# Weight slabs 0 and 1 side by side over the tiles of x, and the first head norms one slab later

## The edit

SyncE issues the loads of slab 1 right behind those of slab 0, after the first and second tile of x. ScalarE, VectorE and GpSimd split the pieces of both slabs in turn. TensorE runs a tile's three matmuls of slab 0 and then those of slab 1, tile by tile; from slab 2 on it takes one slab at a time as before. The mean square and `after(0)` move from slab 2 (behind tile 2) to slab 3 (behind tile 0), `after(1)` from slab 2 (tile 7) to slab 3 (tile 6), `after(2)` from slab 3 (tile 6) to slab 4 (tile 3), `after(3)` from slab 4 (tile 5) to slab 4 (tile 7); `after(4)` stays in slab 5 (tile 6).

```diff
@@ -233,7 +233,7 @@
                     if g > RAW:
                         sp.wait_ge(w_lo_ready, g - RAW)
                     else:
-                        sp.wait_ge(rest_ready, N_REST)
+                        sp.wait_ge(rest_ready, 2 * N_REST - 1)
                 sp.dma_start(w_raw[:, g % RAW, :], slabs[g]).then_inc(arrived[g % RAW], 16)
 
             def load_first(g):
@@ -258,10 +258,10 @@
                 sp.dma_start(store[:, k, :], x_t[k]).then_inc(x_arrived[k], 16)
                 if k == 0:
                     load_first(0)
+                    load_first(1)
                 if k == 1:
                     load_rest(0)
-            load_first(1)
-            load_rest(1)
+                    load_rest(1)
             sp.dma_start(hot, onehot).then_inc(tab_arrived, 16)
             sp.dma_start(tabw[0:NBUCKET, :], table).then_inc(tab_arrived, 16)
             for g in range(2, G_FF):
@@ -310,9 +310,9 @@
                                    w_hi[:, g % WS, :].bitcast(F32), ALU.subtract).then_inc(w_lo_ready, 1)
 
 
-            for g in range(2):
-                pool.wait_ge(w_hi_ready, 2 * g + 2)
-                for k in range(FIRST, KT, FIRST):
+            for k in range(FIRST, KT, FIRST):
+                for g in range(2):
+                    pool.wait_ge(w_hi_ready, g + 3)
                     part = slice(P * k, P * (k + FIRST))
                     pool.tensor_tensor(w_lo[:, g, part], w_raw[:, g, part], w_hi[:, g, part].bitcast(F32),
                                        ALU.subtract).then_inc(w_lo_ready if g and k + FIRST == KT else rest_ready, 1)
@@ -370,13 +370,13 @@
             for k in range(KT):
                 if k == 1:
                     hi_part(0, slice(0, FIRST * P), first_arrived[0])
+                    hi_part(1, slice(0, FIRST * P), first_arrived[1])
                 if k == 2:
                     hi_part(0, slice(FIRST * P, D), arrived[0])
+                    hi_part(1, slice(FIRST * P, D), arrived[1])
                 act.wait_ge(x_arrived[k], 16)
                 act.activation(x_hi[:, k, :], store[:, k, :], ACT.Copy,
                                scale=par[:, C_MIX + k:C_MIX + k + 1]).then_inc(x_hi_ready, 1)
-            hi_part(1, slice(0, FIRST * P), first_arrived[1])
-            hi_part(1, slice(FIRST * P, D), arrived[1])
             for k in range(KT):
                 if k == 3:
                     split_hi(2)
@@ -579,19 +579,19 @@
             def split_first(g):
 
                 part = slice(0, FIRST * P)
-                dve.wait_ge(w_hi_ready, 2 * g + 1)
+                dve.wait_ge(w_hi_ready, g + 1)
                 dve.tensor_tensor(w_lo[:, g, part], w_raw[:, g, part], w_hi[:, g, part].bitcast(F32),
                                   ALU.subtract).then_inc(first_ready, 1)
 
             for k in range(KT):
                 if k == 1:
                     split_first(0)
+                    split_first(1)
                 dve.wait_ge(x_hi_ready, k + 1)
                 dve.scalar_tensor_tensor(out=x_lo[:, k, :], in0=store[:, k, :],
                                          scalar=par[:, C_MIX + k:C_MIX + k + 1],
                                          in1=x_hi[:, k, :].bitcast(F32), op0=ALU.mult,
                                          op1=ALU.subtract).then_inc(x_lo_ready, 1)
-            split_first(1)
             for k in range(1, KT):
                 dve.wait_ge(xsq_ready, k + 1)
                 if k > 1:
@@ -965,10 +965,23 @@
             pe.wait_ge(const_ready, 3)
             pe.wait_ge(ident_ready, 2)
 
-            AFTER = {2: 7, 3: 6, 4: 5, 5: 6, 6: 7, 7: 7, 8: 5, 9: 4, 10: 4, 11: 4, 12: 4, 13: 4, 14: 4}
-            for g in range(N_QKV):
-                if g > 1:
-                    pe.wait_ge(w_lo_ready, g)
+            for kt in range(KT):
+                pe.wait_ge(x_lo_ready, kt + 1)
+                for g in range(2):
+                    if kt < FIRST:
+                        pe.wait_ge(first_ready, g + 1)
+                    elif g and kt >= KT - FIRST:
+                        pe.wait_ge(w_lo_ready, 1)
+                    else:
+                        pe.wait_ge(rest_ready, 2 * (kt // FIRST) - 1 + g)
+                    last = slab_part(g, acc(g), from_x, [kt], kt == 0, kt == KT - 1)
+                    if kt == KT - 1:
+                        last.then_inc(slab_done, 1)
+
+            AFTER = {4: {3: 2, 7: 3}, 5: {6: 4}}
+            AFTER_KT = {6: 7, 7: 7, 8: 5, 9: 4, 10: 4, 11: 4, 12: 4, 13: 4, 14: 4}
+            for g in range(2, N_QKV):
+                pe.wait_ge(w_lo_ready, g)
                 if g > 8:
                     qkv_read(g - 3)
                 elif g > 5:
@@ -978,20 +991,15 @@
 
                     pe.wait_ge(ms_ready, 1)
                 for kt in range(KT):
-                    if g < 2:
-                        if kt < FIRST:
-                            pe.wait_ge(first_ready, g + 1)
-                        elif g and kt >= KT - FIRST:
-                            pe.wait_ge(w_lo_ready, 1)
-                        else:
-                            pe.wait_ge(rest_ready, N_REST * g + kt // FIRST)
-                    if g == 0:
-                        pe.wait_ge(x_lo_ready, kt + 1)
                     last = slab_part(g, acc(g), from_x, [kt], kt == 0, kt == KT - 1)
-                    if g == 2 and kt == 2:
+                    if g == 3 and kt == 0:
                         pe.wait_ge(xsum_ready, KT - 1)
                         mean_square(x_sum, bank[6]).then_inc(ms_done, 1)
                         after(0)
+                    if g == 3 and kt == 6:
+                        after(1)
+                    if kt in AFTER.get(g, {}):
+                        after(AFTER[g][kt])
                     if g == 8 and kt == 6:
 
                         pe.wait_ge(tab_arrived, 32)
@@ -1004,7 +1012,7 @@
                     if g == V_B + 1 and kt == 5:
 
                         qkv_read(3)
-                    if g >= 2 and kt == AFTER.get(g, 3 if QKV_KIND[g - 1] != "v" else 5):
+                    if g > 5 and kt == AFTER_KT.get(g, 3 if QKV_KIND[g - 1] != "v" else 5):
                         after(g - 1)
                 last.then_inc(slab_done, 1)
```

## The program it belongs to

```python
h = rms_norm(x, g_mix[l])
proj = h @ w_in[l]
qa, ka, va, qb, kb, vb, ga, gb = jnp.split(proj, splits, axis=-1)
qa = rms_norm(_heads(qa, MOBA_HEADS), q_norm_a[l])
ka = rms_norm(_heads(ka, MOBA_HEADS), k_norm_a[l])
va = _heads(va, MOBA_HEADS)
qb = rms_norm(_heads(qb, SWA_Q_HEADS), q_norm_b[l])
kb = rms_norm(_heads(kb, SWA_KV_HEADS), k_norm_b[l])
vb = _heads(vb, SWA_KV_HEADS)
...
x = x + merged @ w_out[l]
h2 = rms_norm(x, g_ffn[l])
x = x + jnp.square(jax.nn.relu(h2 @ w_ff1[l])) @ w_ff2[l]
```

## Baseline

| | before |
|---|---|
| median of 3 executions | 747.64 us |
| lowest, highest | 747.05, 1429.31 us |
| span of the profiled execution | 745.6 us |
| TensorE (PE) busy | 724.5 us (97%) |
| VectorE (DVE) busy | 459.3 us (62%) |
| ScalarE (ACT) busy | 317.4 us (43%) |
| GpSimd (POOL) busy | 311.4 us (42%) |

### One profiled run, no edit

How to read it: one execution, slowest core, us unless ns; L and a number is a source line. 1 busy time by engine, 2 the same in 40 slices (tenths; PEclk the granted TensorE clock), 3 DMA queues, 4 the chain that set the end, 5 groups by cost and what they waited for, 6 DMA issues and landing times.

```text
span 745.6 us, 9057 instructions
## 1 busy us (share of the span) xinstructions
PE 724.5 (97%) x3226; PEld 583.0 (78%) x3226; DVE 459.3 (62%) x679; ACT 317.4 (43%) x569; POOL 311.4 (42%) x149
## 2 busy tenths in 40 slices
PE   8898889999999999999999999999999999999998
PEld 6675667777777777887888888888888888888887
DVE  6797667878887787687676541156312561155787
ACT  7584665355556555654434322143212432124220
POOL 4485657522221222153344444435344443534542
PEclk9999989999999999999999999999999999999999
DMA  8211032222122222144223232232322323223231
GB/s 280 85 67 57 28 131 84 86 71 65 48 86 85 83 73 62 66 156 155 83 88 111 88 100 98 88 109 84 111 86 87 110 84 113 85 84 113 85 113 57
DMA packets 22909, 69.88 MB, mean 94 GB/s; under 512 B 2731, under 2 KB 4267, under 8 KB 22876
## 3 DMA queue, kind: packets, MB, share of 16 engines
q1 hardware_dynamic: 22876, 69.44, 28.2%
HBM read 67.27 MB, written 2.16 MB: 93 GB/s over the span
## 4 chain that ended last, share of the span: by engine, by line
PE 69%; DVE 19%; ACT 6%; issue 3%; DMA 1%; SPq 1%; POOL 1%; DVEq 0%; ACTq 0%
PE bank L906 21%; PE bank L908 21%; PE bank L907 21%; DVE softmax L726 3%; DVE probs L824 2%; ACT probs L471 2%; DVE pt_lo L616 2%; DVE probs L719 1%; DVE pt_lo L750 1%; DVE store L606 1%; PE bank L1024 1%; DVE probs L744 1%; PE bank L1035 1%; DVE store L603 1%; DVE store L599 1%
## 5 line engine op out<-in xcount | busy, mean ns | idle before, releaser
L309 POOL TENSOR_TENSOR w_lo<-w_raw,w_hi 128x1024 fp32r<-128x1024 f32 x111 | 269.0, 2423 | 400.7 <-ACT w_hi L359 400.5
L906 PE MATMUL bank<-x_hi,w_hi 128*128 128x512 f32 (+1 forms) x600 | 240.0, 400 | 4.2 <-DVE x_lo L590 1.9
L908 PE MATMUL bank<-x_hi,w_lo 128*128 128x512 f32 (+1 forms) x600 | 235.0, 392 | 0.0
L907 PE MATMUL bank<-x_lo,w_hi 128*128 128x512 f32 (+1 forms) x600 | 234.9, 392 | 0.0
L359 ACT ACTIVATE w_hi<-w_raw 128x1024 fp32r<-128x1024 f32 x112 | 118.4, 1057 | 138.5 <-PE bank L908 138.5
L906 PEld LDWEIGHTS bank<-x_hi,w_hi 128*128 128x128 f32 x600 | 114.5, 191 | 35.2 <-issue 5.2
L908 PEld LDWEIGHTS bank<-x_hi,w_lo 128*128 128x128 f32 x600 | 114.4, 191 | 24.1
L907 PEld LDWEIGHTS bank<-x_lo,w_hi 128*128 128x128 f32 x600 | 114.4, 191 | 22.2
L906 PE MATMUL bank<-qk_hi,w_hi 128*128 128x512 f32 x320 | 125.3, 392 | 0.0
L908 PE MATMUL bank<-qk_hi,w_lo 128*128 128x512 f32 x320 | 124.6, 389 | 0.0
L907 PE MATMUL bank<-qk_lo,w_hi 128*128 128x512 f32 x320 | 124.5, 389 | 0.0
(11 more groups left out here) (111 smaller groups left out, 708.9 us busy)
## 6 DMA issues: line engine op xcount, KB each, us to landing
w_raw<-slabs SPq DMA_DIRECT2D x112, 512.0 KB, 3.3
store<-x_t SPq DMA_DIRECT2D x16, 256.0 KB, 2.8
bias_m<-tab_dram SPq DMA_DIRECT2D x8, 256.0 KB, 3.2
out<-store SPq DMA_DIRECT2D x7, 256.0 KB, 2.0
bias_m<-tab_dram SPq DMA_DIRECT2D x8, 128.0 KB, 3.0
w_raw<-slabs SPq DMA_DIRECT2D x2, 384.0 KB, 5.3
w_raw<-slabs SPq DMA_DIRECT2D x2, 128.0 KB, 4.2
out<-store SPq DMA_DIRECT2D x2, 128.0 KB, 1.7
```

The costliest lines, as they stand in the source:

```text
L309: pool.tensor_tensor(w_lo[:, g % WS, :], w_raw[:, g % RAW, :], w_hi[:, g % WS, :].bitcast(F32), ALU.subtract).then_inc(w_lo_ready, 1)
L906: pe.matmul(out_, wh, xh, start=first, stop=False)
L907: pe.matmul(out_, wh, xl, start=False, stop=False)
L908: last = pe.matmul(out_, wl, xh, start=False, stop=end)
```

## Timing with the edit

New time over old: 1.0089, so slower.

The changed kernel takes 753.92 us (median of 4 executions, 753.21 to 755.7) where the kernel before takes 747.91 us: 6.0 us more, and a ratio of 1.0089 with a 95% interval of 1.007 to 1.0107. One early execution of the kernel before, at 1429.31 us, is left out of the ratio. The profiled execution has a span of 751.8 us, against 745.6 us.

What follows compares the result with a forecast made beforehand. The prediction took TensorE, working through 97% of the span and nearly full behind slab 6, as the bound. Early gains do not survive; the norm chain's remaining delay gives 747.6 + 2.5 = about 750 us, range 745.0 to 754.0.

Steps and rivals of the forecast that it cites:

- The sign: Whole kernel: slower, about 750 us against 747.6; within 2% was given 0.98, slower by over 2% 0.01.
- the mechanism up to the first mean of the head norms: Start: late tile 2, slab 2 waiting for slab 0's buffer, low clock, first mean near 32 us instead of 27.6.
- Tile 2: Start of TensorE: ScalarE rounds both slabs' rests (0.85 us each) first, so tile 2 starts near 11 instead of 9.5.
- The forecast gain of almost 1 us there: End of the shared start: slab 1 ends near 19.2 us, where before it ended near 20.
- Slab 2: Its halves reuse slab 0's buffer, free near 18.5: start near 22.4 instead of 20, after three idle us, low clock.
- The first mean: Head norms: the first mean, at 27.6 us before, follows slab 3's first tile and comes near 32.
- 2 to 4 us as left at slab 6: Behind the norm chain: part of the delay is made up as ScalarE no longer waits for slab 2; 2 to 4 remain.
- The chain to slab 5's scaling as what carries the delay: From first head norm to slab 5's scaling: ScalarE and VectorE chain, about 7 us a slab; TensorE waited 2.42 us.
- The wait at the transpose: TensorE's wait for slab 5's scaling, 2.42 us at 58.9 before: TensorE just waits longer there.
- The other side: Whole kernel: 744 us if the clock holds through the short idle time and the norm chain packs tighter.

## Looking back

### Why the prediction was right or wrong

The sign and the range (745 to 754) held, and so did the mechanism up to the first mean of the head norms. The size did not: 2.5 us of loss were forecast, 6.0 us came. That the time, 753.92 us, still lies inside the range is due to the range's width.

**Main cause.** With two slabs side by side over the tiles, both split buffers stay in use until the last tile. Slab 2's weights go into the buffer that slab 0 leaves, now at 19.8 us instead of 14.8; the rounding (1.06 us) and the rests (2.36 us) follow, and TensorE stands idle for 2.96 us and then runs at half its clock for some 3 us. ScalarE waits for the same buffer, for 3.27 us, and its last squares of x, which the head norms need, come late with it. Giving slab 2 a place of its own, with all else as changed, brought 3.4 of the 6.0 us back (750.52 us). Running slab 0 and then slab 1 on TensorE, with the loads and splits as changed, brought back 1.4 us only (752.52 us): slab 2 then waited for no weights, but the tiles of x were late and it began at 23.26 us all the same. The second cause is the later mean square and head norms: by themselves they cost 1.6 us (749.51 against 747.89), and putting them back in the changed kernel brought 1.9 us. The shared start alone, with the norms where they were, cost 4.1 us (752.02 us).

**Tile 2.** TensorE's first matmul on the third tile of x was put near 11 us, because ScalarE must round the later pieces of both slabs first. The kind of wait was right, and 12.05 us measured: ScalarE was idle for 0.80 us until the load, and began at 8.77. The six matmuls per tile then caught up as foreseen: slab 1 ended near 20.35, against 20.05 before. The forecast gain of almost 1 us there did not come.

**Slab 2.** A start near 22.4 us after three idle us, with the low clock behind: 23.47 us, 2.96 us idle, granted clock 0.57 in the window from 24 to 26 us. The wait was right, its place 1.1 us late: slab 0 ended at 19.8 instead of 18.5 us, as tile 2 had been late, and GpSimd's rests took 2.36 instead of 2.85 us. Slab 3 started near 30.7 us instead of 29, 1.1 us earlier than before instead of more than 2.

**The first mean.** Near 32 us was forecast, 33.60 measured. With the shared start alone and the norms where they were it came at 31.81, so the later place adds 1.8 us to the 4.2 us that slab 2's delay gives.

**The step that failed** is the term "2 to 4 us as left at slab 6", of which 2.5 us went into the sum. It took the first mean's delay, forecast as 4.4 us, and let part of it be made up, because ScalarE no longer waits for slab 2 to end. That wait, 1.29 us before, did go, but nothing was made up: 6.0 us at the first mean were 7.0 us at the v transpose of slab 5, and 6.2 us at the end. So the term was too small twice, by 1.6 us at the mean and by all that was to be made up behind it. What stood in the way is that the way from the mean to the transpose (31.3 us before, 32.4 us after) is not a chain of ScalarE and VectorE alone, as the prediction had it. In the changed kernel it runs through the rounding of slab 4, its rests on GpSimd, TensorE's slab 4 and the head sum in it, and back to ScalarE. And ScalarE works in order. The squares of slab 1 held it for 6.41 us (4.63 before), and those of slab 3 for 3.41 us, until TensorE's later sums were done, and slabs 4's and 5's rounding stood behind them: slab 4's began over 5 us after its buffer was free. TensorE paid 1.92 and 1.54 us, at places where the kernel before shows no wait for weights. The Trainium skill, in "PSUM — Partial Sum Buffer", section "Engine vs sequencer instructions", calls the queues of ScalarE, VectorE and GpSimd strict FIFO, and this trace agrees: in the 6.41 us ScalarE took nothing from behind the waiting square, though slab 4 was loaded by then and its buffer free for the last 2.1 us of them. The diff shows the moved sums; what had to be looked up was which weights stand behind their consumers in ScalarE's program.

**The chain to slab 5's scaling as what carries the delay** was right in outcome: with the refinement of the scale for v left out, the chain was two microseconds shorter and the kernel 2.0 us faster (751.80 us), though the 95% intervals of the two just touch. The wait at the transpose was forecast to grow and did by 0.35 us only (2.42 to 2.77), since TensorE itself came late as well, through slabs 4 and 5.

**The other side**, 744 us with the clock holding and the norms packing tighter, did not happen in any run: the median of each was above that of the kernel before.

What stays open is the last 2.6 us that remain when slab 2 has its own buffer. With the norms put back as well, 2.0 us remained (749.79 us), so the later norms account for 0.6 us of it by the medians, which is inside the scatter. The late tiles of x are not shown to be the rest: in the one trace of that last kernel the v transpose began 1.1 us earlier than before, the extra time of that execution lies behind it, and no run here looked for the cause there.

### What to carry to other kernels

Doing two items side by side over a shared stream makes both end at the end, and whatever is freed by the first item's end is freed late by nearly a whole item. Before interleaving, ask what the next item waits for the first to release: a buffer of its own for that one item was worth 3.4 of 6.0 us here.

When an instruction moves later on one engine, look at which in-order engine waits for it, and what stands behind that wait. Here a sum moved by one slab held up the rounding of a weight slab that needed nothing from it, and the engine that was to profit from the move waited for that slab.

A delay that enters a chain of dependent work ahead of the bound engine is not made up because one wait in it has gone. Follow the chain of work that ended last from the delay to the bound engine before calling any of it slack, and then take a piece off it to see whether the total follows.

### What the runs showed of the hardware

VectorE's time for one and the same instruction depends on GpSimd. From the timeline of the changed kernel, the rests of slab 3 by GpSimd and two equal subtractions (L616) by VectorE:

```profile
26.62 2.77 POOL L309 TENSOR_TENSOR w_lo<-w_raw,w_hi 128x1024 fp32r<-128x1024 f32 x1 [3.21 <-ACT w_hi L359]
...
27.06 2.88 DVE L616 TENSOR_TENSOR pt_lo<-store,pt_hi 128x512 fp32r<-128x512 f32 x1
...
34.20 0.68 DVE L616 TENSOR_TENSOR pt_lo<-store,pt_hi 128x512 fp32r<-128x512 f32 x1
```

Alone it takes 0.68 us. Begun at 27.06 us while GpSimd works (26.62 to 29.39 us), it ends at 29.94, 0.55 us after GpSimd. At half its speed it would have been done near 28.4 us (an estimate: twice 0.68 us from 27.06). The Trainium skill, in "SBUF — State Buffer", section "SBUF: two separate sides", describes a port pair that VectorE, in an instruction with two inputs in SBUF, and GpSimd hold in turn for a whole instruction; the row agrees with blocking rather than with a shared rate. A copy seems to have met the same in the kernel without the refinement: it began at 60.76 us while GpSimd worked from 59.87 to 62.28, and ended at 62.57, after 1.81 us.

Idle times of one length were followed by the low clock in one run and not in another. TensorE waited at slab 4 for 1.93 us in the kernel with the later norms alone and for 1.96 us in the changed kernel with an own buffer for slab 2. The window behind that wait, in the first of them (columns as above):

```profile
36.00:38.00 2.00, 2.00 (x7) 1.52 (x6) 0.67 (x2) 1.26 (x2) 1.92 (x2) 0.50 0.67 244
```

and in the second:

```profile
38.00:40.00 2.00, 2.00 (x10) 1.66 (x9) 1.82 (x2) 0.22 (x2) 1.29 (x1) 1.00 0.47 180
```

The granted clock is 0.50 in one, the lower level of 1.2 GHz, and 1.00 in the other. The own-buffer run had its low stretch at 46 to 48 us instead, behind a wait of 1.49 us at slab 5. So a low stretch belongs in an estimate for such a wait as a chance and not as a certainty.

The kernel before, on one core, ran between 744.98 and 749.71 us in 25 executions. A difference of 2 us is a matter of many runs here, and not of one trace.
